# Keys of the hybrid decoder layer: products of chunks 1 to 3 on VectorE instead of GpSimd

**Trace summary.** One profiled execution on the slowest core, in us unless ns is written; L12 is line 12 of the kernel. 1 busy time (PEld: TensorE's weight loads), 2 busy tenths in 40 slices (PEclk: granted clock), 3 DMA queues, 4 the chain that ended last, 5 costly groups with the idle time before them and its releaser, 6 DMA issues.

```text
span 967.2 us, 14697 instructions; the slowest of 8 cores (962.2 to 967.2 us)
## 1 busy us (share of the span) xinstructions
PE 866.4 (90%) x4448; PEld 401.0 (41%) x4448; DVE 543.8 (56%) x742; ACT 464.6 (48%) x686; POOL 181.1 (19%) x218
## 2 busy tenths in 40 slices
PE   1289869787989897999999999999999999999998
PEld 1234424343434343444444444444444444444443
DVE  4547645653474344324256788884356778778322
ACT  2334566576677776888723445454113434434000
POOL 3001032013102621000002332330001332331000
PEclk9989989999999999999999999999999999999999
DMA  8998375372301211955547877761686444331232
GB/s 163 185 201 171 55 125 92 47 137 43 52 23 55 67 45 43 209 161 148 159 121 188 161 131 118 122 114 36 189 217 148 70 69 85 66 65 23 91 126 88
DMA packets 54651, 106.63 MB, mean 110 GB/s; under 512 B 28592, under 2 KB 29872, under 8 KB 54192
## 3 DMA queue, kind: packets, MB, share of 16 engines
q0 software_dynamic: 13968, 47.73, 30.5%
q1 hardware_dynamic: 40608, 57.96, 21.1%
HBM read 129.29 MB, written 16.78 MB: 151 GB/s over the span
## 4 chain that ended last, share of the span: by engine, by line
PE 66%; DVE 11%; issue 9%; DMA 6%; ACT 6%; POOL 1%; DVEq 0%; ACTq 0%; POOLq 0%; SPq 0%
PE ps L666 23%; PE ps L565 16%; PE ps L683 16%; PE ps L632 5%; PE ps L649 4%; DMA arena<-w_v 4%; DVE arena L1021 3%; DMA arena<-x 2%; DVE arena L1024 2%; ACT arena L774 2%; DVE arena L919 1%; ACT arena L707 1%; DVE arena L931 1%; DVE arena L876 1%; ACT arena L750 1%
## 5 line engine op out<-in xcount | busy, mean ns | idle before, releaser
L666 PE MATMUL ps<-arena 128*128 128x512 bf16 x1408 | 307.3, 380 | 4.9 <-DVE arena L865 2.8
L565 PE MATMUL ps<-arena 128*128 128x512 bf16 x1056 | 273.6, 395 | 28.1 <-DVE arena L919 16.1
L666 PEld LDWEIGHTS ps<-arena 128*128 128x128 bf16 x1408 | 137.7, 98 | 172.9 <-issue 9.2
L565 PEld LDWEIGHTS ps<-arena 128*128 128x128 bf16 x1056 | 101.9, 101 | 154.1 <-issue 55.9
L774 ACT ACTIVATE arena<-ps 128x1024 bf16<-128x1024 f32 (+2 forms) x160 | 140.1, 895 | 51.0 <-PE ps L636 28.1
L683 PE MATMUL ps<-arena 128*128 128x512 bf16 x704 | 152.3, 379 | 0.9 <-DVE arena L1024 0.9
L1021 DVE SCALAR_TENSOR_TENSOR arena<-ps,arena 128x1023 f32<-128x1023 f32 x88 | 112.6, 1279 | 64.9 <-POOL arena L1134 32.5
L1024 DVE SCALAR_TENSOR_TENSOR arena<-ps,arena 128x1022 f32<-128x1022 f32 x88 | 112.8, 1282 | 9.2
L803 ACT ACTIVATE arena<-ps,arena 128x1024 f32<-128x1024 f32 x88 | 96.1, 1108 | 41.8 <-PE ps L666 41.6
L683 PEld LDWEIGHTS ps<-arena 128*128 128x128 bf16 x704 | 68.8, 98 | 84.1 <-issue 1.3
L632 PE MATMUL ps<-arena 128*128 128x512 bf16 (+1 forms) x320 | 90.5, 354 | 9.3 <-ACT arena L774 8.3
(11 more groups left out here) (89 smaller groups left out, 634.6 us busy)
## 6 DMA issues: line engine op xcount, KB each, us to landing
arena<-w_up POOLq DMA_DIRECT2D x44, 512.0 KB, 6.4
arena<-x SPq DMA_DIRECT2D x32, 512.0 KB, 5.3
arena<-w_ada POOLq DMA_DIRECT2D x24, 512.0 KB, 8.7
arena<-x1d SPq DMA_DIRECT2D x24, 512.0 KB, 5.4
x1d<-arena SPq DMA_DIRECT2D x16, 512.0 KB, 3.2
out<-arena SPq DMA_DIRECT2D x16, 512.0 KB, 3.2
arena<-w_down POOLq DMA_DIRECT2D x22, 256.0 KB, 8.0
arena<-w_out SPq DMA_DIRECT2D x8, 512.0 KB, 3.9
```

The costliest lines, as they stand in the source:

```text
L565: ins = pe.matmul(bank(BANK[u]), lhs, rhs, start=kc == 0, stop=kc == 7)
L666: ins = pe.matmul(P[:, t2 * 512:(t2 + 1) * 512], UPAN[idx % 3][:, kc, gv * 128:(gv + 1) * 128], H2T[:, kc, hf * 1024 + t2 * 512:hf * 1024 ...
```

**Starting point.**

- median of 3 runs: 968.37 us (966.52 to 969.49)
- profiled execution: 968.96 us
- its span on the slowest core, core 1: 967.2 us
- spans of the 8 cores: 962.2 to 967.2 us
- mean granted TensorE clock: 0.980 on core 1, 0.980 to 0.982 on all
- TensorE busy: 866.4 us (90%)
- VectorE busy: 543.8 us (56%)
- ScalarE busy: 464.6 us (48%)
- GpSimd busy: 181.1 us (19%)

**Task.**

```
h = RMSNorm(x) * (1 + scale1) + shift1;   p = h @ W_in
q, k, v, forget logits, xin, B, C = columns of p
q, k = RMSNorm over each head's 64 columns, times q_norm_g / k_norm_g
A = causal softmax(q.k/8 + F[t] - F[s]) @ v,   F = cumsum(log sigmoid(forget))
conv = B * causal_dwconv3(C * xin)
x = x + gate1 * (concat(A, conv) @ W_out)
h2 = RMSNorm(x) * (1 + scale2) + shift2;   u = causal_dwconv3(h2 @ W_up)
x = x + gate2 * ((silu(u_gate) * u_val) @ W_down)
```

**Patch.** The unit "km" is gone from all chunks, and every K product is a unit "kd" of VectorE, at the same place of SEQ. In chunks 1 to 3 it reads QC, waits for the copy (v_qc) and for RS (a_rs), and counts up v_k. All waits on p_k become waits on v_k, and those that ordered GpSimd's products against its other work go. Tiles, banks and the order of all other units stay.

```diff
@@ build_sequence
-            put(now + 1.5, ("qm" if u[2] < 4 else "km" if u[1] else "kd",) + key)
+            put(now + 1.5, ("qm" if u[2] < 4 else "kd",) + key)
@@ fin_read
-        return ("p_k", 8 * (tc - 1) + 2 * (k + 1)) if tc else ("v_k", 2 * (k + 1))
+        return "v_k", 8 * tc + 2 * (k + 1)
@@ TensorE, first score of a chunk
-                        pe.wait_ge(s["v_k"], 8)
-                        if tc:
-                            pe.wait_ge(s["p_k"], 8 * tc)
+                        pe.wait_ge(s["v_k"], 8 * (tc + 1))
@@ VectorE, unit "kd"
                     dve.wait_ge(s["a_rs"], k)
+                    src = QC[k % 2] if tc else bank(BANK["qk", tc, n])
+                    if tc:
+                        dve.wait_ge(s["v_qc"], k - 8)
                     for h in (2 * (n - 4), 2 * (n - 4) + 1):
                         rows, z = halves(h)
-                        dve.tensor_tensor(out=KPAD[rows, h, 0:512], in0=bank(BANK["qk", tc, n])[rows, :], in1=RS[k % 2][rows, :],
+                        dve.tensor_tensor(out=KPAD[rows, h, tc * 512:(tc + 1) * 512], in0=src[rows, :], in1=RS[k % 2][rows, :],
                                           op=ALU.mult).then_inc(s["v_k"], 1)
@@ GpSimd
-                elif u[0] == "km":
-                    _, tc, n = u
-                    k = N["rl", tc, n]
-                    pool.wait_ge(s["a_rs"], k)
-                    pool.wait_ge(s["v_qc"], k - 8)
...
-                        pool.tensor_tensor(out=KPAD[rows, h, tc * 512:(tc + 1) * 512], in0=QC[k % 2][rows, :],
-                                           in1=RS[k % 2][rows, :], op=ALU.mult).then_inc(s["p_k"], 1)
@@ GpSimd, unit "cm"
-                    if before(u, "km"):
-                        pool.wait_ge(s["p_k"], 2 * before(u, "km"))
@@ SyncE, unit "x5"
-                        sp.wait_ge(s["p_k"], 24)
+                        sp.wait_ge(s["v_k"], 32)
```

More of the change, by code:

```diff
@@ L34 @@
     "v_g", "v_norm", "v_res", "v_stt", "v_gt", "v_y",
-    "p_wfg", "p_k", "p_cv", "p_fold", "p_edge0", "p_edge", "p_gt",
+    "p_wfg", "p_cv", "p_fold", "p_edge0", "p_edge", "p_gt",
 ]
```

**Predicted.** TensorE, busy 90% of the span, was taken as the bound. Waits 0.65 + 0.65 + 1.8 = 3.1 us plus 1.72 us of clock gave 4.8 us, from 968.37 to 963.6 us; range 959.5 to 969.0.

**Effect.** Change in run time: -0.35%.

The changed kernel takes 965.87 us (median of 20 executions), the kernel before took 968.63 us in the same comparison. The ratio is 0.9965, with a 95% interval of 0.9954 to 0.9976: 3.4 us faster, or 0.35%. The ratio leaves out the executions in which half of the chip or more ran at a lower clock, while the two medians count all of them and so differ by only 2.8 us. The forecast was 963.6 us, 4.8 us faster. So the direction held, the time lies inside the range, and nearly a third of the gain is missing.

What follows compares the result with a forecast made beforehand.

Steps and rivals of the forecast that it cites:

- Where TensorE is held: In 100 to 440 us TensorE waits 16.1 and 7.7 us for VectorE's copy, which waits 16.6 us for GpSimd's product.
- A pair takes 1.40 us: Two key products on VectorE take 1.40 us a block, against 2.59 us on GpSimd.
- First and second chunk, 0.65 us each at the copy: At block 5 the copy starts 0.65 us earlier per chunk, since normalisation L851 stands between product and copy.
- Third chunk, 1.8 us: Blocks 4 and 5: copies come earlier, 1.8 us gained with GpSimd's fold holding the pair, 2.6 us without.
- The rule for the hold-up: A VectorE instruction with two SBUF inputs, started second, is blocked by GpSimd's and ends 0.55 us after it.
- Block 7 at nothing, because TensorE waits nowhere for L954: Block 7's pair delays the convolution's first product about 1.1 us, costed at nothing; without cover 3.3 us in all.
- Clock in chunk 3, 1.72 us: The low-clock stretch at 321 to 325 us stays at 2.4 GHz instead, gaining 1.72 us.
- Clock in chunks 1 and 2: 1.9 us and more of the 2.59 us wait remain there, so no change of granted clock is expected.
- The first: Clock doesn't come back, or another 1.2 GHz stretch appears instead: 3.1 us gained, 965.3 us; chance 0.22.
- The second: TensorE meets the next wait, exponentials or second copy; only 0.5 to 2 us arrive, about 967.2 us; chance 0.18.
- The third: More clock comes back, the stretch at 229 us and one like it vanish: 8.2 us, 960.2 us; chance 0.10.
- The fourth: GpSimd's folds hold VectorE's products of blocks 5, 6, 7 in the third chunk: 3.4 us slower, 971.8; chance 0.08.

Runs made afterwards that it cites:

- the run with xn ahead: Changed kernel with xn of tiles 10 and 14 ahead of block 5's product, chunks 1 and 2: 0.9923; convolution's first product also ahead: 0.9921, repeated 0.9923.
- the run with GpSimd's idle pairs: Changed kernel plus a GpSimd pair of constant products beside each VectorE pair, results never read: ratio 1.0050 to the kernel before.
- blocks 4 and 5 alone: Against the kernel before, VectorE forms keys of blocks 4 and 5 of every chunk, GpSimd those of blocks 6 and 7 in chunks 1 to 3: 0.9979.
- chunks 0 and 3 alone: Against the kernel before, VectorE forms the keys of chunks 0 and 3, GpSimd those of chunks 1 and 2: ratio 0.9966.
- the run with chunks 0 to 2: Against the kernel before, VectorE forms the keys of chunks 0, 1 and 2, GpSimd those of chunk 3: ratio 1.0004.
- 0.8 us put back: Changed kernel with xn of tile 10 computed twice, in front of chunk 1's copy: ratio 0.9961 to the kernel before.

**Why the prediction was right, and where it missed.**

- **Where TensorE is held.** Right. The waits of VectorE for GpSimd are all gone, and TensorE's waits for the copy fell.
- **A pair takes 1.40 us.** Right: 1.41 and 1.40 us, one product 0.689 us.
- **First and second chunk, 0.65 us each at the copy.** Right at the copy (0.62 us both), with xn between product and copy; the run with xn ahead showed what that position costs. But the sum carries both to the end in full, and gives a reason for it ("an advance is kept") only behind 330 us. There it held; in chunks 1 and 2 it did not.
- **Third chunk, 1.8 us.** Near the mark, with other parts: the way from the chunk's second copy to its fourth was 11.23 us on the mean core before and is 9.00 and 9.53 us in the two traces after, 1.97 us less. The first copy gained 1.22 us where 1.40 was put (the pair starts 0.17 us behind the root and the copy 0.11 us behind the pair). The second gained 0.74 us more in the mean, where 0.4 was put. The fold's place is not as fixed as the forecast had it: the pair was held for 0 to 1.43 us, 0.5 in the mean, depending on the core. (The forecast's last list says 1.8 us "after its L752"; its own working gives 1.8 us for the copy's absolute place, and 0.6 us after the root. Measured after the root: 0.74.)
- **The rule for the hold-up.** Right: a held product ends 0.54 us behind GpSimd, 0.55 was put, and the run with GpSimd's idle pairs shows 0.55 us too.
- **Block 7 at nothing, because TensorE waits nowhere for L954.** Its cover was gone in chunk 1 (0.7 us of wait for L956). But with blocks 4 and 5 alone, where that wait is gone, the mean core was no faster (961.5 us in both kernels), so nothing is the right price as far as can be measured.
- **Clock in chunk 3, 1.72 us.** The stretch went, on all 16 cores of two traces (it came back on one core of 8 on the other chip, and on one each with chunks 0 and 3 alone and with xn ahead); the term was mis-sized. I priced it as (1 - 0.57) x 4.00 us, as if TensorE did nothing in it but run at the rate of its clock. The cores of the run with chunks 0 to 2 put it at 1.1 us, and in the whole change it was 1.06 us (3.03 us less the 1.97 up to the fourth copy), so at this place the rate overstates it. That TensorE waits in part of the stretch anyway would explain this, but no run takes it apart. Chunk 3 thus gave 3.03 us in stage E where 3.5 were put. The reason given, that the waits of TensorE fall, is not confirmed either: 0.35 and 1.6 us were put and 0.50 and 0.91 measured on core 5, but core 7 of the second trace still waits 2.20 us, more than before, and has no stretch in E.
- **Clock in chunks 1 and 2, "I expect no change".** This is the step that failed. Stretches at 1.2 GHz appear behind the copies: in D on 14 of 16 cores instead of 6, in B on 7 instead of 3, and C has 8.9 us of them instead of 7.0. They take back nearly all of the 1.3 us: the stages A to D gain 0.18. That nothing of it arrives is shown from three sides: chunk 3 alone gives all, chunks 1 and 2 alone give nothing, and 0.8 us put back costs nothing. That it is the clock is read from the traces: with those products on VectorE, A to D hold 14.1 to 17.9 us at 1.2 GHz in four traces, with them on GpSimd 10.4 to 13.7 in three (12.7 with 0.8 us put back, 8.9 with xn ahead), and at equal time at 1.2 GHz the changed kernel's C is the shorter one. No run forces the clock alone.
- **Rivals.** The first, that the clock doesn't come back or another stretch appears in its place, is half true: it comes back in chunk 3 and is lost in chunks 1 and 2. Its 965.3 us is nearer to the measured time than the forecast. The second (absorbed by the next wait) did not happen in chunk 3, as nothing is lost behind 357 us. The third (a stretch at 229 us goes too) did not come; with xn moved ahead the granted clock is 1.00 over 226 to 236 us on 5 of 8 cores, against none in the changed kernel, though three of the five have a stretch at 222 us instead. The fourth came in part: block 5's pair was held for 0.5 us in the mean and 1.43 us at most, which for that core ate the second copy's whole gain; block 6's first product, held for 1.85 us on core 5 (2.54 instead of 0.69), had idle time behind it. Nowhere did it make the chunk slower than before.

What stays open: why a stretch falls near 184 and 276 us on some cores and not on others, and whether it is the shorter wait ahead of it or the place where TensorE's work then stands that decides. That there are more of them when the products of chunks 1 and 2 are moved is seen in the traces; how the one leads to the other is not shown.

**What to carry to other kernels.**

When work is moved to an engine that works in order, follow what is queued behind it up to the next instruction that the bound engine needs, and order the queue so that what is ready early goes ahead of the wait; here that was worth as much again as the move. A gain of half a microsecond in front of TensorE is not kept for certain when its clock has two levels: read the granted clock for some 50 us behind each gain, on every core and in more than one trace, and put a chance on its being given back. Price a stretch at the lower clock from cores with and without it, at the same place, rather than by its share. And where another engine's instruction can hold the moved one up, look at its place on all cores: on the slowest core alone the fold seemed to cost 0.14 us, on another it cost 1.43.

**What the runs showed of the hardware that was not expected.**

The same small loss or gain on TensorE's path counts several times or not at all, and the time at 1.2 GHz behind it moves with that: 0.8 us added in one place cost nothing (0.9961 against 0.9965), 0.75 us taken from two places brought 3.5 us (0.9923 against 0.9959), and a pair doubled in four places on the path, 1.5 us each, cost 9.8 us. What a stretch of 3.4 us at 1.2 GHz costs depends on its place: 0.4 us at 310.6 us (E: 49.91 to 49.53, one core), 1.1 us near 320 us (E: 50.65 to 49.53), 1.5 us in B (17.1 to 15.6) and 1.6 us in D (17.7 to 16.1), where half the rate would make it 1.7 us everywhere.
